# The ple projection of p made at the start and kept in DRAM, and a first feed-forward unit of seven products

### What is the reference?

```python
x = x + 0.5 * swiglu(rms_norm(x, n_f1), wg1, wu1, wd1)
h = rms_norm(x, n_mix) @ w_in
...
x = x + 0.5 * swiglu(rms_norm(x, n_f2), wg2, wu2, wd2)
gate = jax.nn.sigmoid(rms_norm(x, n_ple) @ w_ple_gate)
x = x + gate * (p.astype(x.dtype) @ w_ple_proj)      # p: (rows, 256), w_ple_proj: (256, 1024)
...
y = rms_norm(x, final_norm)
```

### Which lines change?

- p and `w_ple_proj` are loaded ahead of x. TensorE transposes p, and then makes 24 groups of the projection (eight column tiles by three row blocks), one after each transposed x tile, and the rest behind them. ScalarE evicts each group into a ring of six buffers, and the SyncE queue stores them in pairs to a DRAM tensor.
- At the end tile j of the projection is read back from DRAM instead of being made, and two PSUM sets alternate for the gate product.
- The first unit has seven products as the others have; its last product stands behind two products of the second unit.
- The squares of x for the first norm are taken later, in other buffers.

```diff
+            load_row(*ROWS[0], p_in[0])
+            load_p(0)
+            load_wp(0)
+            load_p(1)
+            load_wp(1)
+            for t in range(4):
                 load_x(t)
+            store_pj(0)
+            load_x(4)
+            store_pj(1)
             load_first(1)
...
+            store_pj(4)
             for name, n in ROWS[1:]:
                 load_row(name, n, small_in)
+            for n in range(5, 7):
+                store_pj(n)
             wait_copied(sp, NTILE + 1)
             sp.dma_start(x_half, x[:, KT // 2:KT, :]).then_inc(spilled, 16)
+            for n in range(7, PJ_GROUPS // 2):
+                store_pj(n)
             ffn(0, *ffn_w1)
...
+            def store_pj(n):
+                blk, j = 2 * n // KT, 2 * n % KT
+                sp.wait_ge(pj_evicted, 2 * n + 2)
+                if n >= 2:
+                    sp.wait_ge(pj_stored[n % 2], 16 * (n // 2))
+                sp.dma_start(pj_dram[:, j:j + 2, blk * TB:blk * TB + TB],
+                             pj_out[:, 2 * n % PJ_BUFS:2 * n % PJ_BUFS + 2, :]).then_inc(pj_stored[n % 2], 16)
...
+            def evict(g):
+                act.wait_ge(pj_full, g + 1)
+                if g >= PJ_BUFS:
+                    n = (g - PJ_BUFS) // 2
+                    act.wait_ge(pj_stored[n % 2], 16 * (n // 2 + 1))
+                act.activation(pj_out[:, g % PJ_BUFS, :], ps[:, g % 4, 0:TB], ACT.Copy).then_inc(pj_evicted, 1)
...
+            rows_as_columns(KT)
+            p_round(0)
+            keep_busy(4)
+            p_round(1)
+            keep_busy(4)
+            p_round(2)
+            proj_group(0)
+            proj_group(1)
+            for t in range(NTILE + 1):
                 x_tile(t)
-                keep_busy(2 if t < HALF_TILES - 1 else 10)
+                proj_group(2 + t)
+            for g in range(NTILE + 3, PJ_GROUPS):
+                proj_group(g)
             ffn(0)
...
-            def first_unit():
-                first_product(0, {1: lambda: x_tile(5), 3: lambda: x_tile(6)})
-                first_product(1, {1: lambda: x_tile(7), 3: lambda: x_tile(8)})
...
+            def first_units():
+                pe.wait_ge(pj_evicted, PJ_GROUPS - 2)
+                product(0, 0, ready=True)
+                wait_copied(pe, NTILE + 1)
+                rows_as_columns(n_rows)
+                product(0, 1, ready=True)
+                pe.wait_ge(pj_evicted, PJ_GROUPS)
+                product(0, 3, ready=True)
...
+                product(0, 4, ready=True)
+                pe.wait_ge(cols_set, 2)
                 product(1, 0)
+                product(1, 1)
+                product(0, 6, ready=True)
...
             for j in range(KT - 1):
...
-                ple_proj(j, range(NB), lambda blk: SETS[SET_B] + blk).then_inc(full[SET_B], 1)
+                project(u_ple[j], g_gate[j][0], (xg_lo, xg_before(3)) if j == 0 else None,
+                        {6: last_norm} if j == 0 else {}, norm=3)
...
-                src = result(g_proj[j])
+                dve.wait_ge(ple_in[j % 2], 16 * (j // 2 + 2))
-                dve.tensor_tensor(blocks(h32[:]), src, blocks(sg[:]), ALU.mult).then_inc(ple_set, 1)
+                dve.tensor_tensor(h32[:], pj[j % 2][:], sg[:], ALU.mult).then_inc(ple_set, 1)
```

More of the change, by code:

```diff
@@ L81, in hybrid_trunk, with hi_at, lo_at, take @@
     done = []
-    def take(s, counted=True):
+    def hi_at(u, idx):
+        return FIRST_AT[idx] if u == 0 else HI_AT[idx]
+    def lo_at(u, idx):
+        return FIRST_AT[idx] if u == 0 else LO_AT[idx]
+    def take(s):
         uses[s] += 1
-        released[s].append((released[s] or [0])[-1] + counted)
+        released[s].append((released[s] or [0])[-1] + 1)
         return s, uses[s] - 1
@@ L107, in hybrid_trunk @@
     u_wo = [take_unit(g) for g in g_wo]
-    g_gate = [take(SET_A) for _ in range(KT)]
-    g_proj = [take(SET_B, counted=False) for _ in range(KT)]
+    g_gate = [take((SET_B, SET_A)[j % 2]) for j in range(KT)]
     LAST = [slice(0, 3 * P), slice(3 * P, 6 * P), slice(6 * P, T)]
@@ L124, in hybrid_trunk @@
     NROUND = 3
+    PJ_GROUPS = NB * KT
+    PJ_BUFS = 6
+    SQ_ORDER = (0, 1, 2, 3, 4, 5, 8, 6, 7)
     N_STATE_OUT = 9
@@ L255, in hybrid_trunk @@
         assert KT * P * 4 == WOP
[L257 to L263, removed]
+        xin = [at("xin_0", [P, d], F32, RING + 4 * WOP), at("xin_1", [P, d], F32, RING + 5 * WOP)]
+        for n, slot in ((2, 3), (4, 4), (6, 6)):
+            xin += [at(f"xin_{n + e}", [P, d], F32, OPS + slot * SLOT + e * d * 4) for e in range(2)]
+        xin.append(at("xin_8", [P, d], F32, RING + 6 * WOP))
+        assert d * 4 == WOP and 2 * d * 4 <= SLOT // 2 and KP * T * 4 == SLOT
+        pnat = at("pnat", [P, NTILE + 1, d_ple], F32, OPS)
+        wpst = at("wpst", [P, 2, d], F32, OPS + SLOT)
+        wph = at("wph", [P, 2, d], F32R, OPS + 2 * SLOT)
+        wpl = at("wpl", [P, 2, d], F32R, OPS + 2 * SLOT + SLOT // 2)
+        hp_hi = at("hp_hi", [P, 2, T], F32R, OPS + 5 * SLOT)
+        hp_lo = at("hp_lo", [P, 2, T], F32R, OPS + 5 * SLOT + SLOT // 2)
+        pj_out = at("pj_out", [P, PJ_BUFS, TB], F32, SPARE + P)
+        assert (NTILE + 1) * d_ple * 4 <= SLOT and PJ_BUFS * TB <= 4 * HT
         xh = at("xh", [P, KT, T], F32R, OPS)
@@ L456, in hybrid_trunk @@
         y_lo = sem("y_lo")
-        p_in = sem("p_in")
+        p_in = [sem(f"p_in{n}") for n in range(2)]
+        ple_in = [sem(f"ple_in{n}") for n in range(2)]
+        pj_full = sem("pj_full")
+        pj_evicted = sem("pj_evicted")
+        pj_stored = [sem(f"pj_stored{b}") for b in range(2)]
         p_full = sem("p_full")
@@ L798, in load_first, with load_p @@
                 cs = slice((n - 1) * P, n * P)
[L799 to L803, removed]
+                sp.dma_start(wpair[0][:, :, cs], column_tile(ffn_w1[0], cs)).then_inc(wp_landed[0], 16)
+            def load_p(n):
+                if n == 0:
+                    sp.dma_start(pnat[:, 0:4, :], a["p_prompt"][0, 0, 0:4 * P].rearrange("(t p) c -> p t c", p=P)
+                                 ).then_inc(p_in[0], 16)
+                    return
+                sp.dma_start(pnat[:, 4:NTILE, :], a["p_prompt"][0, 0, 4 * P:seq].rearrange("(t p) c -> p t c", p=P)
+                             ).then_inc(p_in[1], 16)
+                sp.dma_start(pnat[0:dec, NTILE, :], a["p_sample"][0, 0]).then_inc(p_in[1], 16)
@@ L804, in _ @@
+            load_row(*ROWS[0], p_in[0])
[4 more added lines that the diff above has]
+            for t in range(4):
                 load_x(t)
+            store_pj(0)
+            load_x(4)
+            store_pj(1)
             load_first(1)
-            for t in range(HALF_TILES, NTILE + 1):
-                load_x(t)
             load_first(2)
+            load_x(5)
+            load_x(6)
+            store_pj(2)
+            load_x(7)
+            load_x(8)
@@ L875, in _, with load_pj @@
             ffn(1, *ffn_w2)
+            def load_pj(j):
+                if j == 0:
+                    for b in range(2):
+                        sp.wait_ge(pj_stored[b], 16 * PJ_GROUPS // 4)
+                elif j > 1:
+                    sp.wait_ge(ple_set, j - 1)
+                sp.dma_start(pj[j % 2][:], pj_dram[:, j, :]).then_inc(ple_in[j % 2], 16)
             for j in range(KT):
@@ L879, in _ @@
                 if j == 1:
[L880 to L886, removed]
+                    sp.wait_ge(prod, made(2 * UNITS - 1, 5))
+                    load_pj(0)
+                    load_pj(1)
+                elif j > 1:
+                    load_pj(j)
             for t in range(NTILE + 1):
@@ L1281, in ffn_rest, with wp_half_hi @@
                     down(f, w)
[L1283 to L1291, removed]
+            def wp_half_hi(n):
+                cs = slice(n * d // 2, (n + 1) * d // 2)
+                act.wait_ge(ple_in[n], 16)
+                act.activation(wph[:, :, cs], wpst[:, :, cs], ACT.Copy).then_inc(wp_hi, 1)
@@ new lines, in evict, with entry_rest @@
+            def evict(g):
[4 more added lines that the diff above has]
+                act.activation(pj_out[:, g % PJ_BUFS, :], ps[:, g % 4, 0:TB], ACT.Copy).then_inc(pj_evicted, 1)
+            def entry_rest(f):
+                u = UNITS * f
+                act.wait_ge(spilled, 16 * (f * (KT + 1) + 1))
+                first_sum(u + 1, 0, hq[:, 0, :])
+                for idx in (3, 2, 4, 5, 6):
+                    w_op_hi(u + 1, idx)
+                if f == 0:
+                    first_norm_copies()
+                act.wait_ge(g_set, gated(PAIRS * f, 1))
+                silu(0)
+                first_sum(u + 1, 2, hq[:, 3, :])
+                act.wait_ge(g_set, gated(PAIRS * f, 2))
+                silu(2)
+                act.wait_ge(g_set, gated(PAIRS * f, 3))
+                silu(1)
+                first_sum(u + 1, 3, hq[:, 5, :])
+                w_op_hi(u + 2, 0)
+                w_op_hi(u + 2, 1)
+                act.wait_ge(dve_rd, drained(u, 4))
+                silu(3)
```

(183 more changed lines are left out.)

393 lines of the change are left out of this document (129 added, 264 removed).

### What did one profiled run look like?

The page is one execution under the profiler, slowest core; times in us unless marked ns, Lnnn a source line. Parts: engine busy times, 40 slices in busy tenths (PEclk is TensorE's granted clock), DMA queues, the critical chain, the costliest instruction groups (busy, mean ns, idle before and its releaser), DMA issues.

```text
span 1936.5 us, 36474 instructions
## 1 busy us (share of the span) xinstructions
PE 1923.5 (99%) x14808; PEld 1908.3 (99%) x14808; DVE 1297.5 (67%) x1847; ACT 758.0 (39%) x1076; POOL 82.2 (4%) x63
## 2 busy tenths in 40 slices
PE   9999999999999999999999999999999999999998
PEld 9999999999999999999989999999999999999998
DVE  7967767667886874244446597676677696868634
ACT  7533333334342454121164363333333352434624
POOL 0000000000000002010040100000000000000121
PEclk9999999999999999999999999999999999999999
DMA  6232232325451532111132032323223354541202
GB/s 201 86 102 82 102 124 82 104 82 209 180 201 40 167 117 75 44 37 29 32 129 66 22 111 94 132 84 104 82 82 112 114 201 169 182 151 56 88 23 90
DMA packets 142703, 202.87 MB, mean 105 GB/s; under 512 B 5752, under 2 KB 116048, under 8 KB 139152
## 3 DMA queue, kind: packets, MB, share of 16 engines
q1 hardware_dynamic: 142608, 201.51, 30.9%
HBM read 146.58 MB, written 54.91 MB: 104 GB/s over the span
## 4 chain that ended last, share of the span: by engine, by line
PE 91%; DVE 6%; ACT 1%; issue 1%; DMA 0%; DVEq 0%; POOL 0%; ACTq 0%; SPq 0%; POOLq 0%
PE ps L2781 65%; PE ps L2705 21%; DVE wr_lo L1739 1%; DVE xl L2488 1%; PE ps L2847 1%; PE ps L3074 0%; PE ps L3094 0%; PE ps L2969 0%; PE ps L3100 0%; PE ps L2935 0%; PE ps L3031 0%; PE ps L2730 0%; DVE acc L1718 0%; DVE x L2004 0%; DVE op_lo L1771 0%
## 5 line engine op out<-in xcount | busy, mean ns | idle before, releaser
L2781 PE MATMUL ps<-op_hi,wr_hi 128*128 128x264 f32 x3640 | 741.6, 285 | 3.3 <-DVE sr L1864 1.8
L2781 PE MATMUL ps<-op_lo,wr_hi 128*128 128x264 f32 x3640 | 742.5, 285 | 0.0
L2781 PE MATMUL ps<-op_hi,wr_lo 128*128 128x264 f32 x3640 | 741.6, 285 | 0.0
L2781 PEld LDWEIGHTS ps<-op_hi,wr_hi 128*128 128x128 f32 x3640 | 566.3, 188 | 4.6 <-issue 2.5
L2781 PEld LDWEIGHTS ps<-op_lo,wr_hi 128*128 128x128 f32 x3640 | 564.6, 188 | 0.0
L2781 PEld LDWEIGHTS ps<-op_hi,wr_lo 128*128 128x128 f32 x3640 | 564.1, 189 | 0.0
L1121 ACT ACTIVATE wr_hi<-wr_raw 128x512 fp32r<-128x512 f32 (+1 forms) x268 | 162.1, 618 | 361.8 <-DVE wr_raw L1749 137.6
L2705 PE MATMUL ps<-xh,wh 128*128 128x352 f32 x888 | 196.9, 329 | 1.1 <-DVE tg L2613 0.5
L2705 PE MATMUL ps<-xh,wl 128*128 128x352 f32 x888 | 190.0, 322 | 0.0
L1739 DVE TENSOR_TENSOR wr_lo<-wr_raw,wr_hi 128x512 fp32r<-128x512 f32 (+1 forms) x268 | 174.0, 672 | 22.6 <-ACT wr_hi L1121 17.0
L1121 ACT ACTIVATE wr_hi<-wpair 128x512 fp32r<-128x512 f32 (+1 forms) x201 | 122.7, 615 | 151.0 <-PE ps L2781 137.1
(11 more groups left out here) (320 smaller groups left out, 1689.4 us busy)
## 6 DMA issues: line engine op xcount, KB each, us to landing
h_ops<-hq SPq DMA_DIRECT2D x22, 1848.0 KB, 7.0
op_raw<-h_ops SPq DMA_DIRECT2D x28, 1056.0 KB, 8.2
wpair<-in_w_ffn_up SPq DMA_DIRECT2D x22, 1024.0 KB, 5.4
wpair<-in_w_ffn_gate SPq DMA_DIRECT2D x21, 1024.0 KB, 9.0
wpair<-in_w_ffn_down SPq DMA_DIRECT2D x16, 1024.0 KB, 8.8
wst<-in_w_in SPq DMA_DIRECT2D x22, 512.0 KB, 3.8
op_raw<-h_ops SPq DMA_DIRECT2D x14, 792.0 KB, 5.3
wpair<-in_w_ffn_down SPq DMA_DIRECT2D x8, 768.0 KB, 5.5
```

What stands on the lines that cost most here:

```text
L2781: last = pe.matmul(ps[:, out + h, 0:TQ], w_[idx][:, m, :], x_[:, n, h * TQ:h * TQ + TQ], start=idx in (0, 1, 3) and m == 0 and w_ is wr_hi ...
```

### What were the times without the change?

| | before |
|---|---|
| time, median of 3 | 1938.46 us (1938.32 to 1938.70) |
| span of the profiled execution | 1936.5 us |
| TensorE busy | 1923.5 us, 99% |
| VectorE busy | 1297.5 us, 67% |
| ScalarE busy | 758.0 us, 39% |
| DMA moved | 202.87 MB, mean 105 GB/s |

### What did the forecast say?

TensorE was taken to bound both changed places: the end gives 22.6 to 24 us, the start costs 22 to 24 us, nearly cancelling. Forecast 1937.3 us, 80% between 1932 and 1943.5 us.

### Faster or slower?

The edit hardly moved the run time (+0.45%).

The changed kernel took 1947.26 us (median of 4, 1945.85 to 1948.50) against 1938.58 us (median of 4, 1938.32 to 1938.70) for the kernel before on the same chip: ratio 1.0045, 95% interval 1.0032 to 1.0057. It is 8.7 us slower. The profiled execution is the fastest of the four, 1945.85 us with a span of 1943.9 us.

A forecast was written before the change was run, and what follows sets the result against it.

The forecast's parts named there:

- The step that failed: Start: TensorE is the bound; 24 projection groups and nine transposed x tiles take 23.2 + 8.9 us, to 41.6 us.
- the 9.5 assumed: Start: with p and its weights loaded first, projections begin near 9.5 us, an estimate.
- the 21.5 to 23.5 us allowed for seven products and operand waits: First unit: seven products at 2.93 us and 1 to 3 us of operand waits, reaching 66 to 68.5 us.
- The store ring: Start: later stores queue behind the 2112 KB spill, 8.8 us to landing, holding the first product until about 44.5 us.
- Operands for the first unit: First unit: 1 to 3 us of waiting for operands; ScalarE carries 24 evictions besides squares and splits.
- The end: End: taking out 24 groups of six projection matmuls and the transposes of p gives 22.6 to 24 us.
- The 20.3 us for 126 matmuls: End: the 21 projection groups ahead of the last gate tile, removed, are worth 20.3 us.
- 2.3 for transposes: End: the 18 transposes of p, removed, are worth 2.3 us.
- The last three groups: End: they run beside a tail of ScalarE and VectorE work, so removing them gives at most 1 us.
- the eighth product: First unit: one product fewer, 2.9 us; with the filler it is the real gain, most of it taken by waits.
- The rival: Start: store waits and late operands for products 4 and 5 add up to 6 us, ending at 1943 us; slower: 0.27.
- the 2.9 us allowed: Start: projections and x tiles end at 41.6 us, but blocked stores hold the first product until about 44.5 us.

The follow-up runs named there:

- both start edits: The changed kernel with all nine x tiles issued ahead of the projection stores and the 2112 KB spill issued behind the last of them: 1939.60 us, ratio 1.0003.

### Why was the prediction wrong?

The forecast was 1937.3 us, a gain of about 1 us; the kernel took 1947.3, 8.7 us more than before.

**The main cause.** At the start the order of the transfer queue starves TensorE. x tile 5 was issued behind a store that waits for an eviction and behind 1 MB of weights. TensorE idled 4.04 us for it and then worked with a granted clock of 0.50 from 26 to 30 us. With all x tiles issued ahead of the stores, and nothing else changed, the kernel took 1941.3 us. That is 5.9 of the 8.7 us. In the traces the first product then came 7.7 us earlier: tile 5 was transposed 3.8 us earlier, the work behind it lost 2.5 us less to the lower clock, and the next wait was 1.3 us shorter. Filler matmuls in the same wait, with which tile 5 came no earlier, kept the clock at 1.00 and gave 1945.3 us, 2.0 us less, with intervals that overlap. Whether the store or the weights ahead of tile 5 delayed it more was not separated.

**The step that failed.** The forecast took the start as bound by TensorE: "24 groups and nine transposed tiles of x are 23.2 + 8.9 us of TensorE, to 41.6 us". The sum itself came out. With x first and the spill last, the first product began at 42.05 us; the projections started at 11.2 us instead of the 9.5 assumed, and they and the x tiles took 30.9 us instead of 32.1. But the forecast supposed that x arrives in time, though the diff puts stores that wait for ScalarE between the x loads of one queue. No term stood for that, and none for the clock that a gap costs. The first product came at 52.2 us where 44.5 was forecast, and with the x tiles first it came at 44.5 us. These 7.7 us are the whole miss at the start: from the first product to the first gate product of the end the kernel took 20.7 us more than the kernel before from its second unit (1776.3 against 1755.6), less than the 21.5 to 23.5 us allowed for seven products and operand waits.

**The store ring.** That the later stores would stand behind the 2112 KB spill was right. The spill took 9.3 us to land, ScalarE waited 3.72 us for a store, and TensorE 3.54 us for ScalarE. The Trainium skill, "DMA: Bandwidth & Descriptors", section "Queues, rings and completion order", says that each DMA engine takes descriptors in ring order; the trace agrees, as the store issued 1.5 us after the spill landed 8.6 us later. As a cost it was masked. With the spill behind the stores alone, the time was 1947.6 us, no gain: operand 4 was then waited for 2.6 instead of 0.7 us. With x first as well, the edit brought 1.7 us (1941.3 to 1939.6), but these two intervals overlap, and in the traces the first gate product came only 0.5 us earlier.

**Operands for the first unit.** The forecast allowed 1 to 3 us of waiting for operands and named ScalarE, "which now carries 24 evictions", as what takes most of the gain. In the changed kernel operand 4 was waited for 0.7 us. With both transfer waits gone, 3.5 us of waits remained. Evictions cut to an eighth of their columns left the time at 1939.8 us and the longest wait at 2.59 us, so the evictions are not the reason. VectorE worked without a gap up to the operand that was waited for. ScalarE gave its part of it 1.3 us earlier with the short evictions, and VectorE finished its own 0.2 us earlier. That VectorE is the limit is read from this; no run took work from it.

**The end.** The forecast was 22.6 to 24 us; the traces show 136.4 less 115.4, 21.0 us, and only 18.7 in three other executions, in which the clock fell in the tail and an output transfer took about 2 us longer. The 20.3 us for 126 matmuls and 2.3 for transposes were well sized. What was not in the sum are the waits that this work had covered. The norm's means now wait 1.20 us for VectorE (line 1784), where before TensorE waited 0.53 us after them. The tail now starts with the square of tile 6, which waits 0.92 us for GpSimd's addition:

```profile
1916.61 2.48 POOL L1074 TENSOR_TENSOR x<-x,h 128x1056 f32<-128x1056 f32 x1 [8.23 <-DVE h L2646]
```

```profile
1919.13 1.09 ACT L1667 ACTIVATE fin_sq<-x 128x1056 f32<-128x1056 f32 x1 [0.92 <-POOL x L1074]
```

22.6 less 1.2, plus 0.5, less 0.9 is 21.0. The GpSimd term is put together from this one trace; measured directly, the stretch from the first matmul of the last tile to the end is 31.3 us instead of 30.3. The last three groups, counted at up to 1 us, brought nothing: they had covered a wait of 2.5 us for the sum of squares, now idle. With filler there the clock stayed at 1.00 and the end part took 115.4 instead of 117.7 us; 0.7 us of this is the slower matmuls, the rest a shorter output transfer, of which the clock is not shown to be the cause. The median fell by 0.7 us.

**The sum.** In the profiled executions the start costs 28.4 us and the end gives 21.0, net 7.4. With both start edits the start costs 20.1 us (first gate product at 1820.14 instead of 1800.08 us) and the kernel is level with the one before, 1939.6 against 1938.9. With the tail filled too it took 1938.9 against 1938.8. Thus the eighth product saved, 2.9 us, does not show in these medians. The traces have in its place 3.5 us of operand waits at the start, and an end that gives at most 21.0 us where at least 22.6 were forecast. No run had the seven products without the moved projection, so what they bring alone is open.

**The rival.** The forecast's strongest way to slower was 6 us more of store waits and late operands than allowed, ending at 1943 us. The direction was right. The size fell 4 us short, and the cause was another: the store wait was 3.54 us, near the 2.9 us allowed, and the late operand 0.7 us. Late operands grow to 2.6 us once the store wait is gone, with the late x tile or without it.

### What carries over to other kernels?

When work moves to the start of a kernel, write down the one transfer queue in its order. A store that waits for a result holds up every load behind it, so loads that wait for nothing go first. A large store ahead of small ones that free a ring blocks the ring; here moving it behind them brought nothing on its own, and at most 1.7 us with the loads first. Work taken from a place where an engine was fully busy also covered waits there; subtract those waits from the gain. A gap on TensorE is to be priced with the slow matmuls that may follow it.

### What was not expected of the hardware?

- A wait of 4.04 us cost 2.5 us more behind it, with the granted clock at 0.50 (of 2.4 GHz) from 26 to 30 us.
- A wait of 2.2 to 2.6 us has two outcomes. After 2.20 us before the first product the clock stayed at 1.00 with the x tiles first, and averaged 0.66 from 50 to 55 us with filler in the wait for tile 5. For operand 4 a wait of 2.6 us was followed in one execution by pairs of matmuls 0.24 us apart, in another by pairs 0.44 us apart (rows at 61.98 us above). In the tail, after 2.5 us, the clock over 20 us was 1.00 in two executions, 0.91 in three and 0.83 in one, and the end part took 115.4 and 116.7 us, 117.6 to 117.7 us, and 119.2 us.
- The output transfers at the end differ between executions: the one waited for took 3.29 or 5.30 us. In all executions with the lower clock in the tail one transfer was long, but so it was in one execution at the full clock.
- The four runs of the changed kernel scatter over 2.7 us, those of the kernel before beside them over 0.4; these outcomes are reasons that the traces show, and whether the only ones is open, as the kernel before scattered by 4.9 us on another chip.
